# Forget gates as a product of four column groups, and all low parts of the tail on VectorE

**Trace summary.** One profiled execution on the slowest core, in us unless ns is written; L12 is line 12 of the kernel. 1 busy time (PEld: TensorE's weight loads), 2 busy tenths in 40 slices (PEclk: granted clock), 3 DMA queues, 4 the chain that ended last, 5 costly groups with the idle time before them and its releaser, 6 DMA issues. The chain is left out here.

```text
span 2941.5 us, 46421 instructions
## 1 busy us (share of the span) xinstructions
PE 2808.8 (95%) x18668; PEld 2463.5 (84%) x18668; DVE 1760.1 (60%) x2839; ACT 1190.2 (40%) x1897; POOL 199.9 (7%) x102
## 2 busy tenths in 40 slices
PE   6999999999999999999759999999999999999996
PEld 3888888778778899999738888897787888999995
DVE  4594444526776766676645743444567667666766
ACT  2241333525444444444332413345354445444442
POOL 1211110110000000000021210012000000000000
PEclk7999999999999999999869999999999999999998
DMA  5742112343333332333158311234332333323321
GB/s 218 234 130 51 52 51 73 93 139 94 93 94 93 93 94 88 94 93 94 32 183 244 89 48 51 52 86 122 120 96 86 94 99 93 96 87 94 94 87 69
DMA packets 430644, 293.56 MB, mean 100 GB/s; under 512 B 26493, under 2 KB 392613, under 8 KB 429630
## 3 DMA queue, kind: packets, MB, share of 16 engines
q1 hardware_dynamic: 426128, 288.45, 32.7%
q10 hardware_dynamic: 4302, 2.15, 0.3%
HBM read 267.68 MB, written 23.71 MB: 99 GB/s over the span
## 5 line engine op out<-in xcount | busy, mean ns | idle before, releaser
L1733 PE MATMUL tslot<-g_hi,w_hi 128*128 128x260 f32 (+1 forms) x2496 | 671.6, 323 | 9.8 <-DVE g_lo L2313 6.4
L1733 PE MATMUL tslot<-g_hi,w_lo 128*128 128x260 f32 (+1 forms) x2496 | 665.9, 321 | 0.0
L1733 PE MATMUL tslot<-g_lo,w_hi 128*128 128x260 f32 (+1 forms) x2496 | 663.5, 320 | 0.0
L1733 PEld LDWEIGHTS tslot<-g_hi,w_hi 128*128 128x128 f32 x2496 | 414.6, 189 | 52.6 <-issue 6.9
L1733 PEld LDWEIGHTS tslot<-g_hi,w_lo 128*128 128x128 f32 x2496 | 413.9, 189 | 38.0
L1733 PEld LDWEIGHTS tslot<-g_lo,w_hi 128*128 128x128 f32 x2496 | 414.0, 189 | 37.4
L1704 ACT ACTIVATE w_hi<-w_raw 128x1024 fp32r<-128x1024 f32 x292 | 307.1, 1052 | 331.5 <-PE tslot L2090 311.9
L1708 DVE TENSOR_TENSOR w_lo<-w_raw,w_hi 128x1024 fp32r<-128x1024 f32 x276 | 336.0, 1218 | 1.5 <-ACT w_hi L1704 1.5
L2398 DVE TENSOR_TENSOR cat<-cat,tslot 128x512 f32<-128x512 f32 (+1 forms) x320 | 220.5, 690 | 192.1 <-PE tslot L2090 190.9
L2090 PE MATMUL tslot<-f_hi,w_hi 128*128 128x260 f32 (+1 forms) x1056 | 283.2, 323 | 5.5 <-DVE w_lo L1708 3.3
L2090 PE MATMUL tslot<-f_hi,w_lo 128*128 128x260 f32 (+1 forms) x1056 | 281.8, 322 | 0.0
(11 more groups left out here) (335 smaller groups left out, 3876.0 us busy)
## 6 DMA issues: line engine op xcount, KB each, us to landing
w_raw<-in_ffn_up_dram SPq DMA_DIRECT2D x176, 512.0 KB, 3.7
w_raw<-in_ffn_down_dram SPq DMA_DIRECT2D x88, 512.0 KB, 3.8
x_res<-in_ada_w_dram SPq DMA_DIRECT2D x64, 512.0 KB, 5.6
w_raw<-in_w_in_dram SPq DMA_DIRECT2D x46, 512.0 KB, 4.4
a_raw<-in_ada_w_dram SPq DMA_DIRECT2D x8, 2048.0 KB, 19.1
w_raw<-in_w_o_dram SPq DMA_DIRECT2D x32, 512.0 KB, 5.0
x_hold<-x_res SPq DMA_DIRECT2D x2, 4128.0 KB, 15.1
x_res<-x_hold SPq DMA_DIRECT2D x2, 4128.0 KB, 12.8
```

What stands on the lines that cost most here:

```text
L1733: last = pe.matmul(out[:, at + a:at + b], w[:, kk, :], x[:, kk, t0 + a:t0 + b], start=(kk == 0 and first), stop=(kk == KD - 1 and w is w_lo))
```

**Starting point.**

- time, median of 3: 2938.47 us
- profiled execution: its time, its span: 2943.78 us, 2941.5 us
- granted TensorE clock over the span: 0.969
- TensorE busy: 2808.8 us (95%)
- VectorE busy: 1760.1 us (60%)
- ScalarE busy: 1190.2 us (40%)
- GpSimd busy: 199.9 us (7%)
- layer 0: first product of the projection starts, first pair of its modulation starts: 73.28 us, 105.83 us
- layer 1: modulation block's last instruction on VectorE: 1513.63 us

**Task.**

```python
mod = jnp.dot(jax.nn.silu(c), ada_w) + ada_b
sh1, sc1, g1, sh2, sc2, g2 = jnp.split(mod[:, None, :], 6, axis=-1)
h = rmsnorm(x, norms[0]) * (1 + sc1) + sh1
aq, ak, av, af, bq, bk, bv, bg, ca, cb = split_cols(jnp.dot(h, w_in))   # af: 4 columns of w_in
logf = jax.nn.log_sigmoid((af + b_f).astype(F32))
...
u = ca * jax.nn.sigmoid(cb)
cv, conv_state = causal_dwconv(conv_ctx, u, conv_w, conv_b)
...
mix = jnp.dot(jnp.concatenate([o_a, o_b, o_c], axis=-1), w_o)
x = x + g1 * rmsnorm(mix, norms[1])
h2 = rmsnorm(x, norms[2]) * (1 + sc2) + sh2
up, ffn_state = causal_dwconv(ffn_ctx, jnp.dot(h2, ffn_up), ffn_conv_w, ffn_conv_b)
a, b = jnp.split(up, 2, axis=-1)
x = x + g2 * rmsnorm(jnp.dot(jax.nn.silu(a) * b, ffn_down), norms[3])
```

**Modification.** The tile of forget gates goes. In its place the four columns of `w_in` are loaded into a zeroed buffer of 32 columns, and a plain float32 product puts features of the eight groups of 128 on four column groups of TensorE; a small product with the new constant `pickf` adds the groups and turns the result. This product now follows the first of the ten tiles. The ring of weight buffers and the two result slots shift by one accordingly. In the modulation block the turning of the small vectors moves from the second block of `ada_w` to the fourth. In the tail GpSimd does nothing; VectorE makes the low parts of tiles 2 to 9.

```diff
     put("pick", (r[:, None] % 32) == np.arange(9)[None, :])
+    put("pickf", r[:, None] % 32 == np.arange(HA)[None, :])
...
-        ahead = Ahead(k, [w_in[:, :, COL_CA + DC:COL_CA + DC + P], w_in[:, :, COL_F:COL_F + P]])
+        ahead = Ahead(k, [w_in[:, :, COL_CA + DC:COL_CA + DC + P], w_in[:, :, COL_CA:COL_CA + P]])
...
-                if b == 1:
+                if b == 3:
                     rows_of_vectors()
...
-            for m, col in enumerate([COL_F] + tiles + [2 * HA * DA]):
-                if m == 4:
+            for m, col in enumerate(tiles + [2 * HA * DA]):
+                if m == 0:
+                    sp.wait_ge(wf_zero, 1)
+                    sp.dma_start(wf_pad[:, :, 0:HA], w_in[:, :, COL_F:COL_F + HA]).then_inc(wf_loaded, 16)
+                if m == 3:
                     sp.dma_start(k.x_hold.rearrange("p (a b) -> p a b", b=NT), k.x[:, :, :]).then_inc(x_held, 16)
                     sp.wait_ge(x_held, 16)
...
+            def forget_product():
+                pe.wait_ge(wf_loaded, 16)
+                pe.wait_ge(free[0], 1)
+                for k0 in (0, 4):
+                    for x, first in ((k.h_hi, True), (k.h_lo, False)):
+                        for a, b in CHUNKS:
+                            for g in range(4):
+                                last = pe.matmul(slot[0][32 * g:32 * g + 32, OFF + a:OFF + b], wf_pad[:, k0 + g, :], x[:, k0 + g, a:b].bitcast(F32),
+                                                 start=(k0 == 0 and first), stop=(k0 == 4 and not first), skip_group_check=True)
+                last.then_inc(f_product, 1)
+
+            def forget_rows():
+                pe.wait_ge(free[0], 2)
+                for c in range(TC):
+                    at = c * P if c < NC8 else NT - P
+                    last = pe.matmul(misc[0][:, HA * c:HA * c + HA], ft[:, at:at + P], const(k, "pickf"), start=True, stop=True)
+                last.then_inc(f_done, 1)
...
             def mod_hook(i):
                 def hook(e, kk):
+                    if i == 0:
+                        normed.on_pe(e, kk)
+                    if i == 1 and kk == 0:
+                        forget_rows()
                     if i >= 1 and kk in (1, 5):
                         mod_slot(2 * i - 2 + kk // 4)
                 return hook
 
             for i in range(nt):
-                s = i % 2
-                pe.wait_ge(lo_done, i + 2)
-                pe.wait_ge(free[s], i // 2 + s + 1)
-                product3(pe, slot[s], k.w_hi[s], k.w_lo[s], k.h_hi, k.h_lo, KD, slice(0, P), mod_hook(i)).then_inc(tile_done, 1)
+                s, w = slot_of(i), ring(i)
+                pe.wait_ge(lo_done, i + 1)
+                pe.wait_ge(free[s], i // 2 + (1 if s else 2))
+                product3(pe, slot[s], k.w_hi[w], k.w_lo[w], k.h_hi, k.h_lo, KD, slice(0, P), mod_hook(i)).then_inc(tile_done, 1)
+                if i == 0:
+                    forget_product()
+                    turn_contexts()
...
+                    if i == 0:
+                        act.wait_ge(f_product, 1)
+                        act.activation(ft[:, :], slot[0][:, OFF:OFF + NT], ACT.Copy).then_inc(free[0], 1)
...
-FIRST_DVE = KD + 2
+FIRST_DVE = 2
...
-        @block.gpsimd
-        def _(pool):
-            for n in range(2, FIRST_DVE):
-                st.low(pool, n)
...
             lower(0)
+            st.low(dve, 2)
             sample_probs()
             lower(1)
+            st.low(dve, 3)
             for m in range(1, KD):
                 add_square(0, m)
+                if m < KD - 1:
+                    st.low(dve, m + 3)
```

More of the change, by code:

```diff
@@ L55 @@
                   ("stack", 64), ("headsel", 2), ("sampsel", 8), ("decay", 512), ("xi", 256), ("zeta", 4), ("gchunk", 2),
-                  ("gone", 2), ("pick", 9)):
+                  ("gone", 2), ("pick", 9), ("pickf", 4)):
     CONST[_name] = (_at, _n)
@@ L532, in block_project @@
         u = k.cat[:, 4:6, :]
-        sig = ft = swap
+        sig, ft = swap, k.cat[:, 2, :]
+        wf_pad = sb("wf_pad", [P, KD, 32])
         bf = sb("bf", [P, HA])
@@ L560, in block_project @@
         U_DONE = 3
-        ring = lambda m: (m + 1) % 2
+        ring = lambda m: m % 2
+        slot_of = lambda i: (i + 1) % 2
+        wf_zero, wf_loaded, f_product = (k.sem(n) for n in ("wf_zero", "wf_loaded", "f_product"))
         arena = k.x[:, :, :].rearrange("p a b -> p (a b)")
@@ L587, in _ @@
                         load_pair(n)
-                if 5 <= m < 5 + (PAIRS_LATE - 4) // 2:
-                    for n in range(2 * m - 6, 2 * m - 4):
+                if 4 <= m < 4 + (PAIRS_LATE - 4) // 2:
+                    for n in range(2 * m - 4, 2 * m - 2):
                         load_pair(n)
@@ L613, in _ @@
             plink = Link(pool, mod_link)
+            pool.memset(wf_pad[:, :, :], 0.0).then_inc(wf_zero, 1)
             plink(pool.memset(c_pad[:, :, :], 0.0))
@@ L618, in _ @@
             pool.sem_inc(lo_done, 1)
-            for m in range(2, 2 + nt):
+            for m in range(2, 1 + nt):
                 pool.wait_ge(hi_done, m - 1)
@@ L630, in _, with turn_contexts @@
             pe_spread(k, pe, diag, slot[0]).then_inc(rb_ready, 1)
[L631 to L644, removed]
+            def turn_contexts():
+                pe.wait_ge(side_loaded, 64)
+                for half in range(2):
+                    for j in range(2):
+                        last = pe.matmul(misc[1][:, 240 * j + 120 * half:240 * j + 120 * half + 120],
+                                         crow[:, half, P * j:P * j + P], ident[0:120, 0:120], start=True, stop=True)
+                last.then_inc(ctx_turned, 1)
+            def forget_product():
[14 more added lines that the diff above has]
+                last.then_inc(f_done, 1)
             def mod_product(n):
@@ L662, in turn_tail @@
             def turn_tail():
-                pe.wait_ge(free[1], 4)
+                pe.wait_ge(free[0], 4)
                 for j in range(2):
@@ L703, in hi @@
                 act.activation(k.w_hi[ring(m)][:, :, :], k.w_raw[ring(m)][:, :, :], ACT.Copy).then_inc(hi_done, 1)
-            act.wait_ge(tile_done, 1)
-            act.activation(ft[0:HA, :], slot[1][0:HA, OFF:OFF + NT], ACT.Copy).then_inc(free[1], 1)
             for i in range(nt):
-                if i + 2 < 2 + nt:
-                    hi(i + 2)
-                s = i % 2
+                if i >= 1:
+                    hi(i + 1)
+                s = slot_of(i)
                 res = slot[s][:, OFF:OFF + NT]
@@ L719, in _ @@
                         act.activation(mrow[:, :], misc[1][:, 0:2 * P], ACT.Copy).then_inc(row_ready, 1)
-                act.wait_ge(tile_done, i + 2)
-                if i == 0:
-                    act.wait_ge(f_done, 1)
+                act.wait_ge(tile_done, i + 1)
                 if i < 4:
                     if i == 2:
-                        act.wait_ge(free[1], 3)
+                        act.wait_ge(free[0], 3)
                     if i % 2 == 0:
-                        act.activation(sig[:, :], res, ACT.Sigmoid).then_inc(free[0], 1)
+                        act.activation(sig[:, :], res, ACT.Sigmoid).then_inc(free[1], 1)
+                    if i == 0:
+                        act.wait_ge(f_product, 1)
+                        act.activation(ft[:, :], slot[0][:, OFF:OFF + NT], ACT.Copy).then_inc(free[0], 1)
                     if i == 3:
@@ L736, in _ @@
                     j, dst = i % 2, (k.q_ret if i < 6 else k.k_ret)
+                    if i == 4:
+                        act.wait_ge(f_done, 1)
                     scale = 1.0 if i < 6 else DB ** -0.5
@@ L741, in _ @@
                     else:
-                        act.wait_ge(free[1], 4)
+                        act.wait_ge(free[0], 4)
                     for quad in range(4):
@@ L772, in _ @@
             for j in range(2):
[L773 to L776, removed]
+                dve.wait_ge(free[1], 2 + j)
+                dve.wait_ge(tile_done, 2 + 2 * j)
+                dve.tensor_tensor(u[:, j, :], slot[0][:, OFF:OFF + NT], sig[:, :], ALU.mult).then_inc(free[0], 1)
+                dve.wait_ge(free[0], 3 + j)
                 taps(*((0, 17) if j == 0 else (17, 26)))
@@ L785, in _ @@
                 dve.wait_ge(rope_raw, 3 * (i - 3))
-                dve.wait_ge(free[i % 2], {4: 4, 5: 5, 6: 5, 7: 6}[i])
+                dve.wait_ge(free[slot_of(i)], {4: 4, 5: 5, 6: 5, 7: 6}[i])
                 dve.tensor_tensor(swap[:, :], swap[:, :], rope[:, 1, :], ALU.mult).then_inc(rope_link, 1)
```

**After the run.** The edit cost 0.52% of the run time.

The changed kernel took 2951.52 us (median of 6 runs, 2949.05 to 2958.83) against 2937.14 us of the kernel before (median of 6 runs): a ratio of 1.0052, 95% interval 1.004 to 1.0064. That is slower, and outside the range of the prediction.

The account below looks back on a forecast made before the run. TensorE was taken to bound the projection block; 2 to 6 us gained over both layers, less about 2 us for the vectors' turning in layer 1, made about 2 us less: 2936 us, range 2927 to 2944.

Parts of the forecast that it names:

- Tile against group product: Projection block, TensorE: an 11.3 us tile replaced by a 6.9 us product on four column groups, 4.4 us a layer less.
- Only part of it reaches the end: Before the first modulation pair: TensorE waits some 3 us for weights, losing some clock; 1 to 3 us gained a layer.
- Modulation block: Moving the vectors' turning to the last block: about even in layer 0, avoiding a 6.76 us wait; costs about 2 us in layer 1.
- Tail, nothing: Tail: low parts move between engines that both wait for ScalarE, while TensorE runs without gaps; no time change.
- The strongest way to slower: Group product at half clock (13.8 us), lower clock for the next tile, later modulation blocks: about 2946 us; slower overall 0.13.

**Why the prediction was wrong.**

It forecast 2936 us, no measurable change; the kernel became slower, 1.0052 in a first series of runs and 1.0028 in a second.

**Main cause: the first product of the projection block now waits until ScalarE and GpSimd have come to the last of their share of the norm.** The step that failed was taking the start of that product as unchanged: the prediction gave this term nothing, without a reason. It counted what leaves TensorE and what waits come after it, and never asked what the loop's own waits mean for its first pass. Before, the norm-fed product stood ahead of the loop and waited only for the rows it reads; the change made it the loop's first pass, which also waits for the weight tile's low part and for the result slot. Both were ready, but the two counters that say so are raised by GpSimd and ScalarE behind their share of the norm. It starts 21.2 us instead of 10.75 us after the spread of the norm's scale, TensorE's first work in the block. Running afterwards without holes it takes 13.4 us, not 14.8, so some 9 us a layer are lost; the smaller forget product gives 4.5 and 4.2 back. From the spread to the second modulation pair it is 55.25 and 55.58 us in the two layers against 50.51 and 50.61: 9.7 us in all. With the two waits taken out of the changed kernel the time was 0.9993 (0.9979 to 1.0007) of before; with them put alone into the kernel before it was 1.0078 (1.005 to 1.0105).

**Tile against group product: right.** The prediction took the tile of forget gates, 11.3 us, out of TensorE's time and put the product on four column groups, 6.9 us, in. The group product took 7.1 us at a granted clock of 1.00 (94.0 to 102.4 us), and where both kernels have the waits the difference is 4.5 and 4.2 us.

**Only part of it reaches the end, 1 to 3 us a layer: the mechanism right, the size not.** The prediction had TensorE wait some 3 us for the first modulation pair's weights and lose some clock there. In the changed kernel without the loop's waits it stood 4.19 us in layer 0 and 3.99 us in layer 1, nearly all of the 4.4 us: from the spread to the second pair that kernel takes 50.62 and 50.44 us against 50.51 and 50.61 before. So even without the loop's waits the group product was worth nothing here, because the loads behind the copy of `x` set the time of the first pair. The clock is no loss on top of that. The granted clock of the 8.7 us after the stall was 0.80, which makes some 1.7 us lost (an estimate, 8.7 x 0.20); but the kernel before has its stretch of half clock too, 0.54 from 91.4 to 95.0 us, behind the turns of its gates, and loses as much (3.6 x 0.46). The Trainium skill ("TensorE: Matmul & The Clock Gate", What's actually happening) says that the array's clock has a half and a full state and that an idle array falls to the half one; this trace agrees: ahead of the stall the step between triples of passes is 0.47 us, and the pair behind it takes 1.79 us instead of 1.08. But the clock also falls where TensorE hardly stood: in the changed kernel with its waits the first pair takes 1.93 us and the granted clock is 0.55 from 104.9 to 108.4 us, and from the start of the group product at 94.03 us on no wait was longer than 0.15 us; the 18 small products that turn the gates took 2.14 us from 102.42 us on. What the stall alone does to the clock is therefore not shown.

**Modulation block, about even in layer 0 and 2 us worse in layer 1: borne out by the traces, but within their spread.** From its first product to the spread, the four traces with the small vectors turned after the second block of `ada_w` give 34.30, 34.30, 30.98 and 32.73 us in layer 0, mean 33.1, and the four with them after the fourth block 32.46, 32.49, 30.79 and 33.76, mean 32.4. In layer 1 the means are 27.4 (25.96 to 30.01) and 30.4 us (29.14 to 33.06). The times don't show it: the kernel with only the forget gates' part of the change and the whole change differ by 0.2 us in their medians.

**Tail, nothing: right as far as the traces reach.** From the tail's first product to the spread of its last norm's scale, the eight tails with GpSimd making the low parts (two layers in four traces) take 889.81 to 896.97 us, and the eight with VectorE making them 889.93 to 897.02 us. Either way several lie within 0.5 us of the shortest, so the longer ones are scatter that both versions have. With the low parts on GpSimd again, the changed kernel was still slower than before, 1.0024 (1.0008 to 1.004).

**The strongest way to slower** was named as the group product at half clock, with 2946 us. The 2947.46 us of the second series lie near it by luck: that product ran at full clock.

**What to carry to other kernels.**

When a first, specially treated step is folded into a loop, read each of the loop's waits for that pass: a counter that is raised for form's sake ("this slot is free") is raised where it stands in another engine's stream, behind everything that engine does first. Before a product is made smaller, look which transfer the next step needs and when its load is issued; here, with the new waits taken out, the weights that came behind the copy of `x` swallowed the whole saving. When busy time falls and the span grows, the view of waits names the new one at once.

**What the runs showed of the hardware that was not expected.**

An increment that stands by itself behind an operation doesn't wait for that operation to end. In the changed kernel GpSimd's last low part runs from 79.59 to 81.99 us and the increment of `lo_done` stands behind it, yet the DMA of a weight tile that waits for this counter is issued at 79.59; ScalarE's last high part runs from 80.56 to 81.71 and the increment of `free[1]` behind it lets TensorE start at 80.68. Here the rows are guarded by counters that the operations themselves raise, so nothing is read too early; as a sign that the operation's data is ready such an increment would come too early.

VectorE's subtractions of two operands are held up while GpSimd does one. The low parts of the mixer's output, which VectorE makes at the start of layer 0's tail (`g_lo`, 16 of the same kind), show it: first before, with GpSimd's low parts beside them, then after, without (duration in ns, min/median/max).

```profile
L2313 DVE TENSOR_TENSOR g_lo<-cat,g_hi x16: 677/682/2886, 565.8 to 578.9; 128x512 fp32r<-128x512 f32 x12, 128x520 fp32r<-128x520 f32 x4
```

```profile
L2336 DVE TENSOR_TENSOR g_lo<-cat,g_hi x16: 680/683/691, 568.6 to 581.4; 128x512 fp32r<-128x512 f32 x12, 128x520 fp32r<-128x520 f32 x4
```

The longest falls from 2886 to 691 ns; the eight that ran beside two subtractions of GpSimd took 8.93 us, the same eight without them 4.93 us. The Trainium skill ("GPSIMD Engine Reference", Key points) says that GpSimd shares its interfaces to SBUF with VectorE and that VectorE's instructions with two SBUF inputs contend with it; the two rows agree. TensorE waited only for the first of these low parts, 3.3 us before and 3.0 us after, and GpSimd wasn't at work then; for those that were held up it didn't wait, so the time didn't gain from it.
